# Loading nineteen weight chunks as a transfer of 120 partitions and one of 8

**Profiler page.** The page is one execution under the profiler, slowest core; times in us unless marked ns, Lnnn a source line. Parts: engine busy times, 40 slices in busy tenths (PEclk is TensorE's granted clock), DMA queues, the critical chain, the costliest instruction groups (busy, mean ns, idle before and its releaser), DMA issues.

```text
span 1615.1 us, 18050 instructions
## 1 busy us (share of the span) xinstructions
PE 1096.4 (68%) x5265; PEld 611.2 (38%) x5265; DVE 1060.4 (66%) x2633; ACT 753.7 (47%) x2538; POOL 1029.0 (64%) x1030
## 2 busy tenths in 40 slices
PE   7986777786876577765667668786667746444445
PEld 7974454353453144422233335343225313111111
DVE  2658978665675895865575688675557596767442
ACT  2224446454436453365543643535543747444442
POOL 0006766766666775667765777567776777777772
PEclk9999898887898799977787789888889878667778
DMA  9878999999999999999999999999999999999997
GB/s 346 317 327 315 409 411 412 410 412 409 412 411 410 409 407 411 414 409 409 409 413 412 408 391 410 412 412 409 409 411 391 392 409 409 409 410 409 410 409 280
DMA packets 163299, 641.50 MB, mean 397 GB/s; under 512 B 18522, under 2 KB 18818, under 8 KB 151170
## 3 DMA queue, kind: packets, MB, share of 16 engines
q0 software_dynamic: 147456, 536.94, 83.6%
q1 hardware_dynamic: 15746, 103.43, 15.8%
HBM read 639.24 MB, written 1.05 MB: 396 GB/s over the span
## 4 chain that ended last, share of the span: by engine, by line
DMA 33%; PE 24%; POOL 22%; issue 9%; DVE 7%; ACT 4%; POOLq 0%; ACTq 0%; DVEq 0%; PEldq 0%
DMA v_ring<-in_v,idx_all 28%; PE acc L1617 11%; POOL u_ring L473 9%; POOL v_ring L473 9%; PE bank L1355 4%; DMA u_ring<-in_u,idx_all 4%; PE bank L1359 3%; DVE u_ring L967 2%; PE bank L1333 2%; POOL w_ring L473 2%; POOL arena L473 2%; PE bank L1567 2%; DMA arena<-in_v,idx_all 1%; ACT ez L1235 1%; ACT diag L1243 1%
## 5 line engine op out<-in xcount | busy, mean ns | idle before, releaser
L1617 PE MATMUL acc<-v_ring,diag 128*64 128x512 f32 x1536 | 462.1, 751 | 293.7 <-DMA v_ring<-in_v,idx_all 202.5
L473 POOL DMA_INDIRECT u_ring<-in_u,idx_all x448 | 457.5, 1021 | 278.6 <-issue 134.5
L473 POOL DMA_INDIRECT v_ring<-in_v,idx_all x448 | 449.4, 1003 | 239.0 <-PE acc L1617 121.3
L967 DVE SCALAR_TENSOR_TENSOR u_ring<-u_ring,xrep 128x1024 f32<-128x1024 f32 x336 | 397.7, 1225 | 274.1 <-DMA u_ring<-in_u,idx_all 269.2
L1617 PEld LDWEIGHTS acc<-v_ring,diag 128*64 128x64 f32 x1536 | 134.0, 169 | 598.2 <-issue 329.0
L1026 ACT ACTIVATE arena<-bank 128x512 f32<-128x512 f32 (+1 forms) x58 | 31.0, 552 | 366.5 <-PE bank L1355 185.9
L1238 ACT ACTIVATE act_w<-ez,gz 128x1 f32<-128x1 f32 x512 | 170.3, 380 | 8.5
L1235 ACT ACTIVATE ez<-zz,z 128x1 f32<-128x1 f32 x512 | 170.3, 379 | 8.6
L1230 ACT ACTIVATE zz<-z 128x2 f32<-128x2 f32 x256 | 49.9, 195 | 177.0 <-DVE u_ring L967 121.4
L1617 PE MATMUL acc<-arena,xrep 128*64 128x512 f32 x256 | 74.7, 739 | 82.2 <-DMA arena<-in_v,idx_all 78.2
L1617 PE MATMUL acc<-v_ring,xrep 128*64 128x512 f32 x256 | 72.6, 715 | 79.8 <-DMA v_ring<-in_v,idx_all 79.5
(11 more groups left out here) (179 smaller groups left out, 1395.2 us busy)
## 6 DMA issues: line engine op xcount, KB each, us to landing
w_ring<-in_wall SPq DMA_DIRECT2D x80, 1024.0 KB, 8.4
u_ring<-in_u,idx_all POOLq DMA_INDIRECT x448, 14.3
v_ring<-in_v,idx_all POOLq DMA_INDIRECT x448, 14.2
kept<-in_wall SPq DMA_DIRECT2D x6, 1024.0 KB, 12.7
u_ring<-in_wall SPq DMA_DIRECT2D x4, 1024.0 KB, 10.0
arena<-in_wall SPq DMA_DIRECT2D x3, 1024.0 KB, 10.7
h<-in_x SPq DMA_DIRECT2D x2, 512.0 KB, 8.6
xrep<-in_gains SPq DMA_DIRECT2D x2, 512.0 KB, 14.2
```

The lines of the kernel that those rows point to most:

```text
L473: nc.gpsimd.indirect_dma_start(out=ring[:, r, :], out_offset=None, in_=table, in_offset=bass.IndirectOffsetOnAxis(ap=idx_all[:, at:at + 1] ...
L967: ins = V.scalar_tensor_tensor(out=ring[:, r, :], in0=ring[:, r, :], scalar=1.0, in1=token_rows(first + n)[r % PACK], op0=ALU.mult, op1=AL ...
L1617: ins = M(acc[half(r % PACK), s], diagonal((first + n) * RING + r), ring[:, r, s], start=False, stop=last and q + PACK == RING)
```

**Starting point.**

| | before |
|---|---|
| median of 3 runs | 1618.24 us |
| the profiled execution's own time | 1616.86 us |
| its span in the trace | 1615.1 us |
| PE busy | 1096.4 us (68%) |
| DVE busy | 1060.4 us (66%) |
| POOL busy | 1029.0 us (64%) |
| ACT busy | 753.7 us (47%) |
| moved by DMA | 641.50 MB, mean 397 GB/s |
| read from HBM | 639.24 MB |

**Reference program.**

```python
def peer(h, norm_g, w_q, sub_keys, u, v):
    xn = rmsnorm(h, norm_g).reshape(T, D)
    q = (xn @ w_q).reshape(T, PEER_HEADS, PEER_DKEY)
    s1 = jnp.einsum('thd,nd->thn', q[..., :half], sub_keys[0])
    s2 = jnp.einsum('thd,nd->thn', q[..., half:], sub_keys[1])
    ...                        # top 16 of 16 x 16 candidates: experts, gates
    def chunk(args):
        xc, ec, gc = args
        uc = jnp.take(u, ec, axis=0)
        z = jnp.einsum('td,ted->te', xc, uc)
        act = jax.nn.gelu(z) * gc
        vc = jnp.take(v, ec, axis=0)
        return jnp.einsum('te,ted->td', act, vc)

for layer in range(DEPTH):     # DEPTH = 2
    h = h + (hgrn2_mixer if layer < 1 else dilated_attention)(...)
    h = h + peer(...)
```

**Modification.** Of the 80 chunks that pass through the ring, those at positions 24, 27, 30 and so on to 78 are loaded by two transfers: partitions 0 to 119, and partitions 120 to 127. The bytes are the same. Both transfers add 16 to the slot's semaphore, so the value that TensorE waits for counts the transfers to that slot up to the chunk.

```diff
+FIRST_SPLIT, EACH_SPLIT, SPLIT_AT = 24, 3, 120
+
+def parts_of(at):
+    split = at >= FIRST_SPLIT and at % EACH_SPLIT == 0
+    return [slice(0, SPLIT_AT), slice(SPLIT_AT, P)] if split else [slice(0, P)]
+
+def loads_to(at):
+    return sum(len(parts_of(n)) for n in range(at % WRING, at + 1, WRING))
...
                     if at >= WRING:
                         sp.wait_ge(w_used, WRING + RINGED[at - WRING] + 1)
-                    sp.dma_start(w_ring[:, at % WRING, :], src).then_inc(w_in[at % WRING], 16)
+                    for rows in parts_of(at):
+                        sp.dma_start(w_ring[rows, at % WRING, :], src[rows, :]).then_inc(w_in[at % WRING], 16)
...
                 if kind == "ring":
-                    pe.wait_ge(w_in[at % WRING], 16 * (at // WRING + 1))
+                    pe.wait_ge(w_in[at % WRING], 16 * loads_to(at))
                     return w_ring[:, at % WRING, :]
```

**After the run.** Change in run time: +4.6%.

| | before | after |
|---|---|---|
| median | 1617.74 us (4 runs) | 1693.03 us (4 runs) |
| lowest to highest | 1617.18 to 1619.3 us | 1692.13 to 1694.32 us |
| ratio to before | | 1.0464, 95% interval [1.0446, 1.0483] |
| span of the profiled execution | 1615.1 us | 1692.3 us |

The account below looks back on a forecast made before the run. It took the DMA transfers, nearly all gathers, to bound the kernel. Of at most 43 us gained by sparing one engine in nineteen splits it took about half: 1618 minus 20 is 1598 us, range 1576 to 1625.

Parts of the forecast that it names:

- the transfers bound the kernel: Between 160 and 1400 us the 16 DMA engines, share 1.02 or 1.03 at 402 to 411 GB/s, set the time.
- TensorE's waits to stay: Bytes and waits of PE hardly change; the change acts only through the engines that carry the rows.
- 15 engines and 8 engines: Per split chunk, 120 rows go as eight on each of 15 engines, the other eight as one each on eight.
- a row costs 0.32 us wherever it goes: An engine moves 25.6 GB/s, so each row of 8 KB in a ring load costs it 0.32 us.
- bound of 43 us gained: If the spared engine trails the rest, each of nineteen splits gives back up to 2.24 us, 43 us at most.
- slower case of 1624 us: Engines taking extra rows, or all alike, are the bottleneck: 19 times 0.32 us added; with a wash, chance 0.38 together.
- one engine trails, and sparing it helps: Gathers wait for their slowest engine; each split spares one engine 2.56 us, about 20 us gained in all.
- the extra issues and semaphores cost nothing on the chain: The extra issues cost the idle SP queue 0.33 us each, nothing on the chain.

Follow-up runs that it names:

- loads alone: SyncE alone loads 20 chunks of 1 MB per stage in several forms, all computation left out; whole chunks ran at 412 GB/s, 120 partitions at 208.

**Why the prediction was wrong.**

It forecast 1598 us, 20 us faster; the kernel became 75.3 us slower (1693.03 us).

**The main cause: loaded as a range of neighbouring partitions that is not the whole, rows reach SBUF from several DMA engines in the same group of partitions at once, and a group takes only about 27 GB/s.** A group is four neighbouring partitions and the four that lie 32 further on. Loading the same nineteen chunks as partitions 0 to 63 and 64 to 127 took 1673.89 us, as even and odd partitions 1617.68 us: same bytes, same number of transfers, same number of rows in each. From 160 to 1400 us the kernel before moved 409 GB/s and the changed one 384, which is about 76 us of the stream and so the whole loss. In loads alone, a whole chunk went at 412 GB/s and the 120 partitions at 208. A 32 KB row to a group of its own took 1.21 us, two rows to one group 2.57 us each, four rows 4.82 us each. The Trainium skill's page "SBUF — State Buffer" (section on Door 1, the DMA port swizzle) states these groups: 16 ports, each for four neighbouring partitions and the four 32 further on, with an asymptote of 27.2 GB/s per port; the 27.2 GB/s measured with four rows to a group agree. That engines met two to a group in the 120 partitions is worked out from the time of a row (below); no run lists which engine writes which row.

**The sum, as measured.** With only the 120 partitions loaded the kernel took 1667.85 us: 50.0 us, 2.63 us per chunk, about one more time the 2.56 us that eight rows take unshared, as at half the rate. The 8 partitions bring the other 25.2 us, 1.32 us each, four times one row: partitions 120 to 127 are two groups, and eight engines write to them, four to each. Loading those eight rows a second time over whole chunks cost 24.9 us; loading partitions 0, 4 to 28 a second time cost 4.9 us.

**Right: the transfers bound the kernel.** It took the DMA share of 1.02 at 402 to 411 GB/s as the bound. That stands: the 76 us or so that the stream lost between 160 and 1400 us came through to the end, as 75.3 us. In one dip the rate was 271 and then 251 GB/s over 10 us, 3.6 us at 409 GB/s, and the nineteen splits cost 3.96 us each. The waits of VectorE and TensorE for gathered rows grew by 72.3 and 73.0 us, where the prediction had expected TensorE's waits to stay.

**Right: 15 engines and 8 engines.** It read the 120 rows as eight on each of 15 engines and the other eight as one on each of eight. In loads alone, 15.0 rows of the 120 partitions were under way at a time, and 7.9 of the eight. In the kernel the weight queue has 133 more packets, which fits 19 x (15 + 8 - 16) if each engine ends its share with one. The Trainium skill's page "DMA: Bandwidth & Descriptors" (section on why a DMA increments its semaphore by 16) has the rule, the largest number up to 16 that divides the rows, which is 15 for 120 and 8 for 8; the counts agree.

**Wrong: a row costs 0.32 us wherever it goes.** This was the step that failed. The bound of 43 us gained and the slower case of 1624 us were both worked out from rows per engine alone. That price holds only where each engine writes to a group of its own. In loads alone a row of 8 KB took 0.31 us in a whole chunk, 0.59 us in the 120 partitions and 1.20 us in eight neighbouring ones, about two and four times as long, which fits two and four engines to a group. So the transfer of 120 partitions, in which the prediction saw only 2.56 us less for one engine, cost 2.63 us more each time, and the prediction's slower case was sized at 6 us in place of 75.

**Wrong: one engine trails, and sparing it helps.** Eight rows more in nineteen chunks, on eight engines and each in a group of its own, cost 4.9 us (interval 3.1 to 7.1) of the 6.1 us that they take; the same transfer with 16 columns cost nothing (1617.76 us). So among those eight one was already within 6.1 - 4.9 = 1.2 us of the limit (3.0 us at the low end of the interval), and sparing an engine outside them could bring no more than that, where the prediction took 20 us and had no row that showed a trailing engine. By this estimate the change would have been a few us slower even without shared groups; no run tested that. Whether an engine among the eight is slower than the rest, and which engine the change spares, no run tells.

**Right, and of no weight: the extra issues and semaphores cost nothing on the chain.** With nineteen chunks loaded as two column halves the kernel took 1618.76 us (1.0006 [0.9997, 1.0016]).

**What to carry to other kernels.**

Ask of every DMA into SBUF which groups of partitions it touches and how many engines write to one group at once; load all 128 partitions together, and if a load must be cut, cut its columns or take the even and the odd partitions, not neighbouring ranges. A DMA share near 1 says that packets are under way, not that bytes move: between 160 and 1400 us the share stayed at 1.02 while the rate fell from 409 to 384 GB/s, so read both. Before you spare an engine, show that it is the one that trails: add a little work to the others and see whether the time moves.

**What the runs showed of the hardware that was not expected.**

- Eight rows of 8 KB on partitions 120 to 127, 64 KB in all, cost 1.31 to 1.32 us of a 409 GB/s stream, half of what a whole chunk of 1 MB costs (1 MB / 409 GB/s = 2.56 us).
- Partitions 0 and 32 share a rate (2.56 us for a row of 32 KB), partitions 0 and 64 do not (1.21 us), nor do 0 and 4.
- Rows are not simply dealt to engines as equal runs of neighbours in the list, since two engines would then meet in a group for the even partitions too: these, 64 rows, load at 396 GB/s, the lower 64 at 202.
- Slow writes of the weights also slow the gathers, which run on the same engines at the same time: their queue took 1388 us of each engine instead of 1350 us, with the same 536.94 MB.
